# Attention by halves: the second half woven into the first half's gathers, with VectorE summing part of the gathered rows

## The chip, the cores and the metric

The kernel runs on one core of a Trainium2 chip. Its engines are TensorE (PE in the profile, with its weight loads as PEld), VectorE (DVE), ScalarE (ACT), GpSimd (POOL) and SyncE (SP), each with a queue of its own that it works off in order; they wait for each other through semaphores. The metric is the device time of one execution in microseconds. All data is fp32.

## What is computed

One decoder layer for 1024 tokens of width 1024. Cut to what matters:

```
h = x @ w_in                      # q, k, v of 8 heads; p (4 x 128); gates (2 x 1024)
# differential attention, causal with ALiBi, per head, blocks of 128 queries
a = softmax(q1 k1' s + bias) - lam * softmax(q2 k2' s + bias)
o = rms_norm(a @ v) * (1 - lam_init)
pm = (windowed means of p, minus p) @ pool_w * pool_scale
merged = sigmoid(g_a) * (o @ w_attn_proj) + sigmoid(g_p) * (pm @ w_pool_proj)
y = layer_norm(alpha * x + merged @ w_out)
# PEER: per token 8 heads, top 16 of 16384 experts each
s = (y @ w_q) against sub_keys;  idx, gate = top 16 of the product keys, softmax
out = layer_norm(alpha * y + sum_e gate_e * gelu(u[idx_e] . y) * v[idx_e])
```

## The kernel before

The work has two builders, run one after the other. `build_attention` computes attention for all 1024 tokens: per head the projections of q, k and v over two chunks of 512 tokens (`project`, 24 matmuls of 128x512 each, since every product is made of three of a high and a low part, `split3`), and eight tiles of 128 queries with up to 1024 keys (`scores`, `logits`, exponent, `combine`, `turn`, `values`, then an RMS norm). Projections of the next head stand between the tiles of this one. The result goes to HBM (`o_scr`).

`build_rest` then runs a stage for each half g of the tokens (512 each): 20 units of 24 matmuls (4 for pooling, 16 gates), branch products (8 of 36 matmuls), the output product and first norm of 4 tiles, and the query products and key scores of 8 PEER heads (`stage(g)`). The PEER part walks over 8 tiles of 128 tokens with 128 slots each, 1024 slots in all. A slot is one expert for each of the 128 tokens: GpSimd gathers 128 rows of 2048 floats (u and v together, 1 MB) into one of 8 ring buffers (L953), VectorE multiplies u with y and sums to `dot` (`product`, L1436), ScalarE makes gelu, coefficient and a diagonal matrix of coefficients for two slots at a time (`coefficients`, L1118, L1122, L1128; 4 diagonals), and TensorE adds diagonal x v to the tile's sum in PSUM (`spread`, L1600: two fp32 matmuls of 512 columns, four weight loads). A gather waits until the row 8 slots back is summed. VectorE also searches the top 16 of the head two heads ahead (`retrieve`, spread over 16 slots) and does the tile's second norm (`norm_step`).

The order of each engine's queue is written out by hand: every engine has its own copy of the stage as a generator that yields a slot number before each item, and `woven` lets it advance after the slot's own work. Stage 0 has slots from -4000 on, so it comes before slot 0 but for the last score heads (`score_at`: 16h-69); stage 1 begins at slot 72 and ends with its score heads at slot 560. An item at slot s stands in an engine's queue behind that engine's work for slot s. The second half's scores are needed from slot 480 on.

## Time and profile before

| | |
|---|---|
| time, median of 3 runs (lowest, highest) | 3849.35 us (3846.76 to 3849.93) |
| the profiled execution's own time | 3843.72 us |
| its span | 3841.9 us |
| busy: PE, PEld, DVE, ACT, POOL | 3173.3, 1711.9, 2383.7, 1312.8, 1447.5 us |
| gathers (queue q0) | 1073.81 MB of 1203.34 MB |
| mean granted TensorE clock | 0.953 |

The span is that of the one profiled execution, from its first to its last instruction; the time is what a run takes by the device. Busy shares are averages over stages with different limits, so they have to be read stage by stage. Slot numbers are turned into times by counting VectorE's products: the one of slot 0 starts at 1045.9 us, of slot 512 at 2506.3 us, of slot 1023 at 3825.2 us.

### The profile page before, as it was taken

The page shows a single profiled execution, that of the slowest core. Times are in us where ns is not written, and L with a number is a line of the kernel's source. Part 1 is how long each engine was busy: PE and PEld are TensorE (multiplying, and loading weights), DVE is VectorE, ACT ScalarE, POOL GpSimd, SP SyncE. Part 2 cuts the span into 40 slices and gives each one's busy share as a digit, 9 for nine tenths or more (in the row PEclk, how much of TensorE's full clock was granted, in tenths as well). Part 3 has the DMA queues.
Part 4 walks back from the last instruction along what each step waited for, and adds up shares of the span by engine and source line. Part 5 has one row for each costly group of instructions (what it writes and reads, how often), then busy time and mean ns, then how long its engine had stood idle before and what let it go on. Part 6 is the DMA issues. An engine that isn't in the chain of part 4 may idle for free.

```text
span 3841.9 us, 34099 instructions
## 1 busy us (share of the span) xinstructions
PE 3173.3 (83%) x9592; PEld 1711.9 (45%) x9592; DVE 2383.7 (62%) x5856; ACT 1312.8 (34%) x3737; POOL 1447.5 (38%) x1288
## 2 busy tenths in 40 slices
PE   7888886698899799978897889998777777777776
PEld 5767665577444355534443444443222222222222
DVE  4555555314366687767766676666666667667664
ACT  2333333322133345543333233333333333333332
POOL 2122210241044456545544344333444444344442
PEclk9989896899899999999998999999999999999999
DMA  2000000521599999999999899999999999999997
GB/s 84 17 23 22 22 11 4 226 75 65 186 409 421 418 393 413 420 407 408 406 388 398 337 387 420 420 421 421 417 420 416 414 415 417 416 413 414 418 418 328
DMA packets 190464, 1203.34 MB, mean 313 GB/s; under 512 B 21840, under 2 KB 30032, under 8 KB 58704
## 3 DMA queue, kind: packets, MB, share of 16 engines
q0 software_dynamic: 147456, 1073.81, 68.1%
q1 hardware_dynamic: 42112, 127.43, 8.9%
q8 instruction: 65, 1.06, 0.1%
q14 instruction: 111, 0.91, 0.1%
q10 hardware_dynamic: 720, 0.13, 0.0%
HBM read 1180.31 MB, written 20.97 MB: 313 GB/s over the span
## 4 chain that ended last, share of the span: by engine, by line
DMA 28%; PE 23%; DVE 7%; ACT 3%; issue 3%; POOL 1%; POOLq 0%; DVEq 0%
DMA ring<-uv,idx 27%; PE r_o L1600 18%; DVE ring L1436 5%; PE w_ps L1475 3%; PE w_ps L1586 1%; ACT diag L1128 1%; ACT gel L1118 1%; ACT coef L1122 0%; POOL ring L953 0%; ACT L1103 0%; DMA y_scr<-zn 0%; DVE wo L1244 0%; DVE gates L1240 0%; PE w_ps L1569 0%; DVE yn_e L1414 0%
## 5 line engine op out<-in xcount | busy, mean ns | idle before, releaser
L1600 PE MATMUL r_o<-ring,diag 128*128 128x512 f32 x4096 | 1958.6, 613 | 456.7 <-ACT diag L1128 456.2
L953 POOL DMA_INDIRECT ring<-uv,idx x1024 | 1147.7, 1121 | 1614.0 <-PE r_o L1600 1513.6
L1436 DVE CUSTOM_DVE_ANT_0 ring<-ring,ytok 128x1024 f32<-128x1024 f32 x1024 | 1295.3, 1266 | 681.4 <-DMA ring<-uv,idx 680.3
L1600 PEld LDWEIGHTS r_o<-ring,diag 128*128 128x128 f32 x4096 | 762.4, 193 | 1463.5 <-ACT diag L1128 730.8
L1118 ACT ACTIVATE gel<-dot 128x2 f32<-128x2 f32 x512 | 104.1, 203 | 1695.6 <-DVE dot L1436 1694.7
L1128 ACT ACTIVATE diag<-ident,coef 128x128 f32<-128x128 f32 x1024 | 348.0, 387 | 3.2 <-PE r_o L1600 3.1
L1475 PE MATMUL w_ps<-xh,wb 128*128 128x512 f32 x640 | 270.9, 473 | 37.6 <-POOL wb L926 37.2
L67 PE MATMUL j_ps<-xT_hi,wa 128*128 128x512 f32 x768 | 258.6, 409 | 18.6 <-DVE xT_lo L355 18.6
L1586 PE MATMUL w_ps<-yT,wq 128*128 128x512 f32 x512 | 257.0, 604 | 5.2 <-DMA wq<-wq 4.5
L1122 ACT ACTIVATE coef<-gel,gate 128x1 f32<-128x1 f32 x1024 | 245.9, 287 | 16.8
L250 POOL TENSOR_SCALAR st_a<-st_a 128x1 f32<-128x1 f32 x64 | 12.2, 191 | 489.5 <-ACT sq L305 489.5
L67 PEld LDWEIGHTS j_ps<-xT_hi,wa 128*128 128x128 f32 x768 | 149.9, 195 | 60.8 <-issue 20.6
L1475 PEld LDWEIGHTS w_ps<-xh,wb 128*128 128x128 f32 x640 | 122.4, 191 | 90.0 <-POOL wb L926 38.2
L317 ACT ACTIVATE e<-e,st_a 128x256 f32<-128x256 f32 (+7 forms) x128 | 98.3, 769 | 169.4 <-DVE st_a L431 169.4
L1586 PEld LDWEIGHTS w_ps<-yT,wq 128*128 128x128 f32 x512 | 98.8, 194 | 127.9 <-issue 122.2
L67 PE MATMUL j_ps<-xT_lo,wa 128*128 128x512 f32 x384 | 154.5, 402 | 0.0
L1475 PE MATMUL w_ps<-oh,wc 128*128 128x512 f32 x256 | 120.6, 506 | 22.2 <-POOL wc L932 20.9
L1475 PE MATMUL w_ps<-wo,mt 128*128 128x512 f32 x384 | 118.1, 449 | 15.9 <-DVE mt L1250 11.8
L67 PE MATMUL s_ps<-k,q 64*128 64x512 f32 (+2 forms) x576 | 109.6, 409 | 26.2 <-DVE st_a L426 26.2
L1475 PE MATMUL w_ps<-xl,wb 128*128 128x512 f32 x320 | 126.6, 396 | 0.0
L926 POOL TENSOR_TENSOR wb<-wb_raw,wb 128x1024 fp32r<-128x1024 f32 x40 | 97.7, 2445 | 69.5 <-ACT wb L977 69.1
L426 DVE CUSTOM_DVE_ANT_0 e<-s_ps,bias 128x512 f32<-128x512 f32 (+2 forms) x192 | 98.8, 553 | 7.3 <-DVE bias L414 2.7
(162 smaller groups left out, 3014.5 us busy)
## 6 DMA issues: line engine op xcount, KB each, us to landing
wb_raw<-w_in SPq DMA_DIRECT2D x40, 512.0 KB, 7.7
wq<-wq SPq DMA_DIRECT2D x32, 512.0 KB, 7.9
ring<-uv,idx POOLq DMA_INDIRECT x1024, 13.0
wa_raw<-w_in SPq DMA_DIRECT2D x24, 512.0 KB, 3.3
wc_raw<-w_branch SPq DMA_DIRECT2D x16, 768.0 KB, 8.6
wo_raw<-w_out SPq DMA_DIRECT2D x16, 512.0 KB, 15.7
s_scr<-s_out SPq DMA_DIRECT2D x16, 512.0 KB, 9.6
s<-s_scr SPq DMA_DIRECT2D x64, 128.0 KB, 10.3
```

Source lines behind the costliest of these rows:

```text
L67: ins = nc.tensor.matmul(out, l(lhs[a]), r(rhs[b]), start=first and n == 0, stop=last and n == 3 * len(pairs) - 1)
L317: nc.scalar.activation(e[:, wh, 0:KEYS[s]], e[:, wh, 0:KEYS[s]], ACT.Exp, bias=nmx[:, wh:wh + 1], accum_out=den[:, wh:wh + 1]).then_inc(e_ ...
L426: nc.vector.tensor_tensor_reduce(e[:, wh, c * HALF:c * HALF + n], s_ps[i % 3][:, 0:n], bias[:, start:start + n], SCALE, -3.0e38, ALU.add, ...
L926: nc.gpsimd.tensor_tensor(w[u % 2][1][:], w_raw[raw_buffer(i)[0]][:], w[u % 2][0][:].bitcast(F32), ALU.subtract).then_inc(w_split, 1)
L953: nc.gpsimd.indirect_dma_start(out=ring[t % RING][:], out_offset=None, in_=a["uv"], in_offset=bass.IndirectOffsetOnAxis(ap=idx[:, slot:slo ...
L1118: nc.scalar.activation(gel[:, slot:slot + GROUP], dot[:, slot:slot + GROUP], ACT.Gelu).then_inc(gelu_out, 1)
L1122: nc.scalar.activation(coef[:, slot + j:slot + j + 1], gel[:, slot + j:slot + j + 1], ACT.Copy, scale=gate[:, h, e:e + 1]).then_inc(coef_r ...
L1128: nc.scalar.activation(diag[(t + j) % DIAGS][:], ident[:], ACT.Copy, scale=coef[:, slot + j:slot + j + 1]).then_inc(diag_ready, 1)
L1436: nc.vector.tensor_tensor_reduce(ring[r][:, 0:D], ring[r][:, 0:D], ytok[n % 2][:], 1.0, 0.0, ALU.mult, ALU.add, dot[:, slot:slot + 1]).the ...
L1475: ins = nc.tensor.matmul(out, lhs[l], rhs[r], start=first and i == 0, stop=last and i == 2)
L1586: ins = nc.tensor.matmul(ps[hp % 2][:], wq[hp % 2][:, c * P:(c + 1) * P], yT[:, c, :], start=c == 0, stop=c == DC - 1)
L1600: ins = nc.tensor.matmul(o_ps[n % 2][half][:], diag[t % DIAGS][:], ring[t % RING][:, D + half * HALF:D + (half + 1) * HALF], start=slot == ...
```

## The change

Both builders become one, `build`, with a stage for each half that holds its attention too.

Stage 0 (ahead of slot 0): 44 units of 24 matmuls for 512 tokens (4 pooling, then q, k, v of a head and two gates in turn, `SEQ`), and between them 32 attention steps (8 heads x 4 query tiles, at most 512 keys) at 6 slots each, with q, k, v as plain fp32. Keys and values of the first half go to HBM and come back for the second. Branches, output, norm and scores follow as before; the score heads are at 14h-69.

Stage 1 begins at slot 57: its 44 units, branches and output products are plain fp32 (8 matmuls a unit in place of 24; no high and low copies by ScalarE, GpSimd and VectorE), units 0 to 6 at slots 69 to 97, then 37 units and 32 attention steps at slots 99 + 6k over the first half's 512 keys (chunk c = 0) and up to 512 of its own (c = 1), branches from 304, output and norm from 379, scores from 443. Its gates go through HBM. One PSUM bank serves its units.

In slots 99 to 303, of the slots 24 to 123 of each tile, every odd row is summed by VectorE in place of TensorE (`by_vector`, `add_row`: z += coef x v, 128x1024), from 304 to 442 every fourth. These slots have no `spread` and no diagonal. The second norm's steps move from slots 30, 42 and 44 to 18, 26 and 28, ScalarE's part from 34 to 20 and GpSimd's from 26 to 20, and z is laid down as alpha x y at slot 22 in tiles with such rows.

The diff, cut to its core:

```diff
-BASES = (-4000, 72)
+BASES = (-4000, 57)
+STEP = 6
+NSTEP = H * GT
+T_U = LAND
+T_A = T_U + 4 * (NP + 3) + 2
+T_B, BRANCH_LEN = T_A + 205, 9
+T_N, NORM_LEN = T_B + BRANCH_LEN * DC + 3, 12
+HEAD_LEN = (14, 16)
+SCORES_AT = (-69, 443)
+DO_LOGIT = (1, 1)
+DO_EXP = (3, 5)
+DO_MIX = (5, 6)
+DO_TURN = (8, 7)
+DO_VALUES = (11, 11)
+DO_OSB = (12, 12)
+DO_SQUARE = (13, 13)
+DO_ROOT = (15, 15)
+DO_ON = (17, 17)
+DO_OT = (22, 22)
+def unit_at(g, i):
+    if i < NP + 3:
+        return BASES[g] + T_U + 4 * i
+    i -= NP + 3
+    head, j = (i // 5, i % 5) if i < 5 * (H - 1) else (H - 1, i - 5 * (H - 1) + 5)
+    return BASES[g] + T_A + GT * STEP * head + (0, 4, 8, 14, 18, 2, 6)[j]
+def by_vector(t):
+    if not 24 <= t % SLOTS < SLOTS - 4 or t % 2 == 0:
+        return False
+    return step_at(1, 0) <= t < branch_at(1, 0) or (branch_at(1, 0) <= t < score_at(1, 0) and t % 4 == 1)
...
     @block.scalar
+        def exponents(g):
+            for k in range(NSTEP):
+                m = NSTEP * g + k
+                n = g * HALF + keys_of(g, k, g)
+                yield step_at(g, k) + DO_EXP[g]
+                act.wait_ge(mx_ready, m + 1)
+                for wh in range(2):
+                    nc.scalar.activation(e[g][k % 2][:, wh, 0:n], e[g][k % 2][:, wh, 0:n], ACT.Exp,
+                                         bias=nmx[:, wh:wh + 1], accum_out=den[:, wh:wh + 1]).then_inc(e_ready, 1)
...
             for j in range(GROUP):
-                act.wait_ge(coef_ready, t + j + 1)
+                if by_vector(t + j):
+                    continue
...
     @block.vector
+        def logits(g):
+            for k in range(NSTEP):
...
+                for c in range(g + 1):
+                    n = keys_of(g, k, c)
+                    for wh in range(2):
+                        i = score_no(g, k, c, wh)
+                        yield step_at(g, k) + DO_LOGIT[g] + (2 * c + wh if g else 0)
...
+                        dve.wait_ge(s_ready, i + 1)
...
+                nc.vector.tensor_reduce(nmx, mx.rearrange("p (w c) -> p w c", w=2)[:, :, 0:g + 1], AX.X, ALU.max,
+                                        negate=True).then_inc(mx_ready, 1)
+                yield step_at(g, k) + DO_MIX[g]
...
+                dve.wait_ge(e_ready, 2 * m + 2)
...
+        def outputs(g):
+            for k in range(NSTEP):
+                m = NSTEP * g + k
+                yield step_at(g, k) + DO_OSB[g]
+                dve.wait_ge(o_done, m + 1)
...
+        def transposed(g):
+            for k in range(NSTEP):
+                m = NSTEP * g + k
+                yield step_at(g, k) + DO_OT[g] + 1
+                dve.wait_ge(on_turned, m + 1)
...
+        def add_row(t):
+            n, slot = t // SLOTS, t % SLOTS
+            dve.wait_ge(coef_ready, t + 1)
+            dve.wait_ge(z_based, BASED.index(n) + 1)
+            if DVE_SUMS[t] > 1:
+                dve.wait_ge(vsummed, DVE_SUMS[t] - 1)
+            nc.vector.scalar_tensor_tensor(z[:], ring[t % RING][:, D:], coef[:, slot:slot + 1], z[:], ALU.mult,
+                                           ALU.add).then_inc(vsummed, 1)
...
-            if slot == 30:
+            if slot == 18:
                 shift(n)
-            if slot == 42:
+            if slot == 26:
                 gain(n)
-            if slot == 44:
+            if slot == 28:
                 offset(n)
...
                 product(n, slot)
+                t = SLOTS * n + slot
+                if t >= 2 and by_vector(t - 2):
+                    add_row(t - 2)
+                if slot == 22 and n in BASED:
+                    lay_base(n)
...
     @block.tensor
+                for c in range(DC):
+                    yield unit_at(g, i) + c // 3
...
+                        ins = nc.tensor.matmul(bank[:], w_raw[1][i % 3][:, c, :], x_raw[1][:, c, :], start=c == 0,
+                                               stop=c == DC - 1)
...
+        def scores(g):
...
+                for c in range(g + 1):
+                    yield step_at(g, k) + 2 * c
...
+                    for wh in range(2):
+                        rows = slice(wh * DH, (wh + 1) * DH)
+                        nc.tensor.matmul(score_bank(g, wh)[:, 0:n], q[g][h % 2][rows, qs], source[rows, 0:n], start=True,
+                                         stop=True).then_inc(s_ready, 1)
...
+                for c in range(g + 1):
+                    yield step_at(g, k) + DO_TURN[g] + 2 * c
...
+                yield step_at(g, k) + DO_VALUES[g]
...
+                yield step_at(g, k) + DO_OT[g]
...
+        def stage(g):
+            return merged(units(g), pooling(g), scores(g), turns(g), values(g), outs(g), rest(g))
...
         for n in range(TT):
             for slot in range(SLOTS):
-                spread(n, slot)
+                if not by_vector(SLOTS * n + slot):
+                    spread(n, slot)
                 advance(SLOTS * n + slot)
```

`merged` takes the items of several such streams in order of their slots, the earlier named stream first where two are equal. `step_at(g, k)` is BASES + T_A + 6k, `branch_at` and `norm_at` likewise from T_B and T_N, `keys_of` the keys of a chunk: 512 for the old ones, 128 to 512 for a tile's own.

## Rows read from the trace of the kernel before

**Rows 1.** the page, part 2: GB/s in 40 slices of 96 us

```profile
GB/s 84 17 23 22 22 11 4 226 75 65 186 409 421 418 393 413 420 407 408 406 388 398 337 387 420 420 421 421 417 420 416 414 415 417 416 413 414 418 418 328
```

**Rows 2.** windows, VectorE's products (L1436) alone: span, length, busy (count), clock, DMA

```profile
1045.00:1218.10 173.10, 78.80 (x129) 0.99 0.95 388
1760.00:2028.80 268.80, 129.95 (x192) 0.96 0.99 403
2134.00:2330.00 196.00, 78.18 (x128) 0.96 0.95 371
2330.00:2597.00 267.00, 118.30 (x192) 1.00 1.01 420
2684.00:3826.00 1142.00, 551.60 (x895) 0.99 1.00 414
```

**Rows 3.** windows, all engines: PE, PEld, DVE, ACT, POOL busy, clock, DMA share, GB/s

```profile
744.00:826.70 82.70, 78.05 (x336) 64.10 (x336) 4.37 (x4) 26.43 (x34) 33.01 (x14) 0.98 0.20 64
2684.00:3826.00 1142.00, 839.89 (x1792) 326.55 (x1790) 769.73 (x1936) 361.02 (x1222) 469.21 (x445) 0.99 1.00 414
```

**Rows 4.** timeline: first matmul, first branch product, the way to slot 0

```profile
15.61 0.29 PEld L67 LDWEIGHTS j_ps<-xT_hi,wa 128*128 128x128 f32 x1 [15.61 <-issue]
...
828.41 0.29 PEld L1475 LDWEIGHTS w_ps<-oh,wc 128*128 128x128 f32 x1 [6.78 <-issue]
...
1045.34 0.36 DVE L1375 RECIPROCAL esum<-esum 128x1 f32<-128x1 f32 x2 [8.56 <-ACT gate L1103]
...
1045.88 1.22 DVE L1436 CUSTOM_DVE_ANT_0 ring<-ring,ytok 128x1024 f32<-128x1024 f32 x1
```

**Rows 5.** timeline, TensorE's weight loads: fp32 512 columns, fp32 128 columns, transposes

```profile
997.08 0.19 PEld L1586 LDWEIGHTS w_ps<-yT,wq 128*128 128x128 f32 x1 [0.24 <-issue]
997.51 0.19 PEld L1586 LDWEIGHTS w_ps<-yT,wq 128*128 128x128 f32 x1 [0.24 <-issue]
...
1003.52 0.86 PEld L1569 LDWEIGHTS w_ps<-kT,qT 128*128 128x128 f32 x7 [0.24 <-issue]
...
934.13 1.02 PEld L1540 LDWEIGHTS w_ps<-ident,zn 128*128 128x128 f32 x8
```

**Rows 6.** groups by form, 0 to 565 us: busy us, mean ns

```profile
L426 DVE CUSTOM_DVE_ANT_0 e<-s_ps,bias 128x512 f32<-128x512 f32 x78 | 51.9, 684 | 0.0
...
L317 ACT ACTIVATE e<-e,st_a 128x768 f32<-128x768 f32 x14 | 13.0, 931 | 20.0 <-DVE st_a L431 20.0
...
L444 DVE SCALAR_TENSOR_TENSOR a<-e,st_a 128x1024 f32<-128x1024 f32 x6 | 7.7, 1284 | 0.2
...
L444 DVE SCALAR_TENSOR_TENSOR a<-e,st_a 128x768 f32<-128x768 f32 x6 | 6.1, 1018 | 0.2
...
L442 DVE TENSOR_SCALAR e<-e,st_a 128x768 f32<-128x768 f32 x6 | 3.7, 621 | 0.2
```

**Rows 7.** timeline, one pair of slots in the last stretch

```profile
2906.66 1.22 DVE L1436 CUSTOM_DVE_ANT_0 ring<-ring,ytok 128x1024 f32<-128x1024 f32 x1 [0.91 <-DMA ring<-uv,idx]
...
2907.93 0.20 ACT L1118 ACTIVATE gel<-dot 128x2 f32<-128x2 f32 x1 [3.66 <-DVE dot L1436]
...
2908.56 0.68 ACT L1128 ACTIVATE diag<-ident,coef 128x128 f32<-128x128 f32 x2
2908.99 0.30 PEld L1600 LDWEIGHTS r_o<-ring,diag 128*128 128x128 f32 x2 [2.09 <-ACT diag L1128]
```

**Rows 8.** timeline, ScalarE: exponent's table between two coefficient groups

```profile
2924.15 1.28 ACT L1103 ACT_TABLE_LOAD   x1
2925.44 0.22 ACT L1103 ACTIVATE gate<-gate 128x16 f32<-128x16 f32 x1
```

**Rows 9.** VectorE's waits, 2060 to 2260 us: total us, times, longest

```profile
DVE mt L1250 <- ACT mt L1052: 16.0, 3, 8.6
DVE st_c L1283 <- POOL st_c L938: 14.3, 3, 6.2
DVE zn L1269 <- PE w_ps L1540: 11.6, 2, 5.9
```

More of the change, by code:

```diff
@@ L43 @@
 KB = 1024
-class Place:
-    def __init__(self, nc):
-        self.nc = nc
-    def __call__(self, name, kib, shape, dtype=F32):
-        return self.nc.alloc_sbuf_tensor_at(name, shape, dtype, offset=int(BASE + kib * KB))
-BASE = 16512
-def split3(nc, out, lhs, rhs, pairs, first=True, last=True, before=None):
-    n = 0
-    for i, (l, r) in enumerate(pairs):
-        if before:
-            before(i)
-        for a, b in ((0, 0), (0, 1), (1, 0)):
-            ins = nc.tensor.matmul(out, l(lhs[a]), r(rhs[b]), start=first and n == 0,
-                                   stop=last and n == 3 * len(pairs) - 1)
-            n += 1
-    return ins
@@ L635, in woven, with turn_no, keys_of, merged @@
+def turn_no(g, k, c):
+    return k if g == 0 else NSTEP + 2 * k + c
+def keys_of(g, k, c):
+    return HALF if c < g else (k % GT + 1) * P
+def merged(*streams):
+    heads = [[next(stream, None), stream] for stream in streams]
+    while True:
+        live = [head for head in heads if head[0] is not None]
+        if not live:
+            return
+        head = min(live, key=lambda item: item[0])
+        yield head[0]
+        head[0] = next(head[1], None)
 def woven(stream):
@@ new lines, in rest @@
+            sp.wait_ge(unit, UNITS * (g + 1))
+            if g:
+                for r in range(2):
+                    sp.wait_ge(gate_saved[r], 16 * NGATE // 2)
+                for half in range(2):
+                    sp.dma_start(gates[1][:, DC * half:DC * (half + 1)],
+                                 g_scr[DC * half:DC * (half + 1)].rearrange("j p w -> p j w")).then_inc(gate_back, 16)
+                load_branch(1, 1)
+                yield step_at(g, NSTEP - 1) + DO_ON[g] + 2
+                sp.wait_ge(on_ready, NSTEP * (g + 1))
@@ L821, in stage @@
+            load_out(g)
             for n in range(2, DC):
@@ new lines, in units, with pooling @@
+                ins.then_inc(unit, 1)
+                if SEQ[i][0] == "v":
+                    yield unit_at(g, i) + 4
+                    pe.wait_ge(evac, u + 1)
+                    if i == NP + 2 and g == 0:
+                        pe.wait_ge(consts, 5)
+                    for b in range(GT):
+                        ins = nc.tensor.transpose(bank[:, b * P:(b + 1) * P], vT[g][:, b * P:(b + 1) * P], ident[:])
+                    ins.then_inc(v_turned, 1)
+        def pooling(g):
+            for i in range(NP):
+                b = NP * g + i
+                yield unit_at(g, i) + (7 if g else 9)
+                bank = ps[2 + b % 2]
@@ new lines, in outs @@
+        def outs(g):
+            for k in range(NSTEP):
+                m = NSTEP * g + k
+                yield step_at(g, k) + DO_OT[g]
+                pe.wait_ge(on_ready, m + 1)
+                if g == 0 and k:
+                    pe.wait_ge(o_ready, m)
+                if g:
+                    behind = min(k + 3, NSTEP - 1)
+                    pe.wait_ge(logit_done, score_no(1, behind, 1, 1) + 1)
+                nc.tensor.transpose(out_bank(g)[:, 0:P], on[:], ident[:]).then_inc(on_turned, 1)
```

1429 lines of the change are left out of this document (674 added, 755 removed).

## The prediction

> **What bounds the kernel now.** I read the page's slices first, then the stretches, then single instructions. The slices [rows 1] show two kernels in one: some 1000 us in which almost nothing is moved, then 2800 us at about 410 GB/s. The second part is the 1024 gathers of 1 MB. Counting VectorE's products in stretches [rows 2] gives its pace: the last stretch holds 448 of them (the count of a window is two per product) in 1142 us, 2.55 us a slot, with DMA share 1.00. There DMA is the bound: TensorE is busy for 840 of the 1142 us and VectorE for 770, which is 1.72 us a slot [rows 3]. Where the second half's stage is woven in, slots take 2.69 to 3.06 us [rows 2]. So the end is set by the time before slot 0 plus 1024 slots at the pace of whichever resource, or whichever chain of waits, is slowest in each stretch.
>
> **Part 1: the time before slot 0.** Before, slot 0 starts at 1045.9 [rows 4]: VectorE waited there for ScalarE's exponent, which stands in ScalarE's queue behind the first half's query products. From the first branch product (828.4) to it are 217.5 us [rows 4]. The change takes the projections and attention of the second half out of all that lies ahead. What is left:
> Projection units: 44 of 24 matmuls. 14 such units took 82.7 us [rows 3], 5.9 us each with the clock that was granted.
> Start: the first unit done at 26 us, an estimate: the first matmul stood at 15.6 us [rows 4], but the second weight block is now queued behind x, two branch blocks and the broadcast gains, and ScalarE waits for it within its x copies. Six more units 35, pooling and its waits 9: attention starts at 70.
> Attention, first half: per head 5 units, and on TensorE score pairs for 128 to 512 keys 2.15 us (a 512-column fp32 matmul is two loads 0.43 apart [rows 5], the two 64-row halves taken as running side by side), 10 transposes at 0.12, 10 value products at 0.24 [rows 5], the rest 0.9: 6.4 us. 37 units 218, 27.5 of 32 steps 44/0.93 = 47: 265. Then 4.5 steps with no units to hide behind, each a loop of logits, two exponents and the mix, 4.8 us: 22; the last chain 6; 4% for waits, 10. Branches start at 371 (bounds 345 and 405).
> From there 217.5 as before; 9 more because HEAD_LEN 14 puts 1.25 more query products (16 x 0.43 us each) ahead of slot 0; 8 for a halved clock after the quiet tail. Slot 0 at 606 (575 to 645) against 1045.9: a gain of 440.
>
> **Part 2: the slots.**
> Slots 0 to 57: rest of the first half's scores, 2.69 us as before [rows 2]: 153. Slots 57 to 99: 12 alone (31), then seven fp32 units of 16 loads x 0.43 = 6.9, 30 sums of 1.72 and pooling waits: 109. Together 140.
> Slots 304 to 379, branches: DMA 2.53 a slot plus 15 MB of weights and gates at 415 GB/s, 2.9; before 2.80 [rows 2]: 218. The VectorE rows (19 of 1.28 us) and the fp32 products fit beneath that.
> Slots 379 to 443, output and first norm: before 3.06 [rows 2]; the high and low copies of mt are gone, a gain, nine VectorE rows are new: 2.97, 190. Slots 443 to 580: 2.78 in the window from 2330 us [rows 2]: 378. 444 slots at 2.55: 1131. From the last product to the end as before: 17.
> The second norm at slots 8 to 28 costs nothing: the same instructions, hidden beneath the row's transfer; GpSimd, which runs up to eight gathers ahead, has its root done. With that cover gone it would be one wait of some 5 us in seven tiles, 35.
>
> Slots 99 to 304 hold 32 attention steps of the second half, six slots each, with 37 units. By busy time VectorE is the fullest: 205 x 1.72 = 353; 75 rows at 1.28 (a scalar_tensor_tensor of 1024 elements [rows 6]) = 96; per step, with 832 keys on average taken 6% above the 768 rows, four logits 2.5, scaling 0.66, mixing 1.08, small ones and copies 1.4, 5.8 in all: 186. Sum 635, 3.1 us a slot. TensorE: 37 x 6.9 + 32 x 3.8 + 130 x 1.72 = 600. DMA: 590. That is the lower bound.
> But the queues run in order, and now VectorE waits for TensorE in the middle of the slots. An even slot's sum can't start until VectorE has made the next, odd product: from the product's start to the sum's first load it is 2.33 us (2906.66 to 2908.99) [rows 7], and the sum itself takes 1.72. All attention work of that slot stands behind it in TensorE's queue, and VectorE's next product and row stand behind the attention item for which it waits. Per step there are three such turns:
> Old keys' logits to new keys' logits (from the product of slot +2 to that of +4): 2.33 + 1.72 + transposes 0.44 + unit parts, 3.4 on average (a third is six loads, 2.57) + scores 0.7 + logit 0.5 = 9.1.
> Slot +4 to +6: 2.33 + 1.72 + 0.28 + unit parts 2.57, 4.3, 4.3, 0 + transpose and its copy 0.7: 8.0 on average (5.4 by VectorE itself where there is no unit).
> Slot +6 to +8: ScalarE ends the coefficients 2.3 after the product's start [rows 7], loads the exponent's table 1.28 [rows 8], two exponents 2 x 0.98 [rows 6]: 5.6; the mix 2.1, osb 0.25, then product 1.15, search 0.5, logit 0.65: 10.4; a sigmoid with its own table or a copy stands ahead in half of them, and TensorE is late in one of four: 11.5.
> Sum 28.6 a step against 20 of VectorE's busy time. 32 steps 915; in slots 124 to 151 and 252 to 279 VectorE adds no rows and TensorE has twice the sums: 9.3 steps x 3.9 = 36; head 7 has few units, -18; 13 slots after, 39; clock at 0.965 on the 16 us of a step that are TensorE's, 13. I take 985 us, 4.8 us a slot. That such waits are real shows in the norm stretch of before: eight waits of VectorE for ScalarE, GpSimd and TensorE cost 41.9 us, 5.2 each [rows 9], in 200 us.
> TensorE's granted clock was 0.96 in the norm stretch with its waits and 0.99 in the steady one [rows 2]. The Trainium skill (TensorE: Matmul & The Clock Gate, HAM oscillation) says that bursts of matmuls parted by waits let the clock fall to half again and again. By that rule this stage, 60% busy with waits in each step, would be the place; it is case 4 below.
>
> Sum: 606 + 153 + 140 + 985 + 218 + 190 + 378 + 1131 + 17 = 3818 of span, against 3841.9; the execution's own time lies 1.8 above its span, the median of the runs 5.6 above that: 3825.
>
> **Rivals.**
> 1. The chain holds, at some 2.8 us lost in each of three turns a step: 3825, own range 3740 to 3900. The gain of 440 ahead of slot 0 is nearly all given back in slots 99 to 304, which took some 2.8 us each before. Chance 0.50 (0.30 faster by over 0.2%, 0.08 within 0.2%, 0.12 slower).
> 2. The offsets in slots and the ring of eight rows hide the turns wholly or for the most part. Wholly, the stage runs at VectorE's busy sum: 640 for 985, total 3480. With a third of each turn left, 32 x (20 + 3) + 39, it takes 775, total 3615, which I take for this case; up to 3740. For it: before, slots with units took 2.80 with few waits of VectorE. Against it: there VectorE needed nothing from TensorE within two slots, and rows that lie ready don't help an engine that stands still. Chance 0.25.
> 3. Slower: each turn costs what the norm stretch showed, 5.2 us for 2.8: 32 x (20 + 15.6) + 39 = 1180, total 4020. It decides from 3.1 us a turn (29.4 us a step, stage 1009 us). For it: those waits are measured; against it: there TensorE carried a backlog of sums, which it can't have here. Chance 0.18.
> 4. TensorE loses its clock in the stage: at 0.75 the 16 us become 21.3, 32 x 5.3 = 170 more: 3995. Against it: 0.96 in the norm stretch. Chance 0.07.
>
> **Numbers.** About 0.2% is what a measurement of this kernel can tell from no change. Faster 0.30 + 0.25 = 0.55; within 0.2% 0.08; slower 0.12 + 0.18 + 0.07 = 0.37. The range leaves out the lower third of case 2 (0.08), half of case 3 (0.09; by how long a turn is, it spreads over 3900 to 4100) and the upper half of case 4 (0.03): 3540 to 3960. The bounds of slot 0, 31 us earlier and 39 later, lie within it.
>
> **What would show it.** Right: the first product near 606; slots 99 to 304 at 4.6 to 5.0 us and near 220 GB/s of rows; VectorE's waits for ScalarE's exponent, TensorE's scores and transposes of some 3 us in each of 32 steps; no wait for the ring there; 2.55 a slot after slot 580. Wrong: that stage at 3.1 to 3.4 (case 2), PEclk below 0.9 in it (case 4), or a first product past 645. The forecast hangs most on the unit parts that stand in TensorE's queue ahead of scores, and on the first half's attention being bound by TensorE.

## The result: 4002 us, slower, and where the time went

The changed kernel takes 4002.11 us (median of 4 runs, 3997.57 to 4013.82) against 3848.06 for the kernel before (4 runs on the same chip): a ratio of 1.0406, 95% interval 1.0382 to 1.0429. Forecast were 3825 and a range up to 3960. The profiled execution took 4013.82 us with a span of 4012.0; it was the slowest of the four, 12 us above their median, so small differences of other kernels' stages against it can be off by that much.

First the pace, read as in [rows 2]: windows of the changed kernel from one product of VectorE to another, slots 0, 57, 99, 304, 379, 443, 580 and 1023 (products alone; columns: window, length, VectorE busy and count, two to a product, granted clock, DMA share, GB/s).

```profile
629.00:783.50 154.50, 70.17 (x115) 1.00 0.95 387
783.50:927.70 144.20, 51.62 (x84) 0.95 0.92 367
927.70:2043.20 1115.50, 251.41 (x410) 0.84 0.64 223
2043.20:2287.60 244.40, 91.88 (x150) 0.89 0.98 380
2287.60:2483.50 195.90, 78.42 (x128) 0.94 0.96 374
2483.50:2861.30 377.80, 169.22 (x274) 1.00 1.01 421
2861.30:3996.00 1134.70, 546.88 (x887) 0.99 1.00 413
```

| stretch | forecast us | measured us |
|---|---|---|
| to slot 0 | 606 | 629 |
| slots 0 to 57 | 153 | 154 |
| 57 to 99 | 140 | 144 |
| 99 to 304, attention of the second half | 985 | 1115 |
| 304 to 379 | 218 | 244 |
| 379 to 443 | 190 | 196 |
| 443 to 580 | 378 | 378 |
| 580 to 1023 and the end | 1131 + 17 | 1134 + 17 |

The gain ahead of slot 0 came: 1045.9 [rows 4] to 629.4, 416 us. Slots 99 to 304 took it back and more: 5.44 us a slot; the same 205 slots took 572 us before, 543 less. Of the 194 us by which the span of 4012 misses the 3818 of the sum, 130 lie in this stage, 26 in the branches, 23 before slot 0. The page shows it as a trough of granted clock and of bytes moved (40 slices of 100 us):

```profile
PEclk9998899999888778888788998999999999999999
...
GB/s 151 74 69 37 105 104 367 413 378 295 226 201 206 217 217 204 239 218 191 221 378 369 377 388 363 420 420 420 420 415 413 419 416 419 408 419 416 412 417 331
```

The same stage with all engines (PE, PEld, DVE, ACT, POOL busy, clock, DMA share, GB/s):

```profile
927.70:2043.20 1115.50, 803.69 (x2087) 367.02 (x2085) 599.07 (x1480) 397.91 (x912) 247.41 (x274) 0.84 0.64 223
```

VectorE's 599 us of work were forecast well (635), TensorE's were not: 804 us against 600. Waits of VectorE and of TensorE in this window (total us, times, longest):

```profile
DVE e L1025 <- PE w_ps L1436: 220.3, 46, 12.4
DVE st_a L1036 <- ACT e L723: 134.7, 32, 8.4
DVE o L1063 <- PE w_ps L1488: 128.5, 28, 8.8
DVE osb L1056 <- PE w_ps L1474: 21.3, 7, 5.0
```

```profile
PE r_o L1612 <- ACT diag L875: 311.4, 100, 7.0
```

VectorE waits for scores (L1436), exponents (L723) and turned outputs (L1488): the three turns of the forecast. TensorE waits only for the diagonals of the row sums, three times a step, 3.1 us each. **TensorE's busy time and this one wait are 803.7 + 311.4 = 1115.1 us, the whole stage.** Busy and idle time fill a stage for any engine; what the sum tells is that TensorE waits for nothing else. Whether its work is what the stage costs is for the experiments to show. One step shows how the two engines alternate (timeline: start, length, idle before it and what ended it; `ring` by DVE is a slot's product, L1612 a row's sum):

```profile
1301.10 1.22 DVE L1308 CUSTOM_DVE_ANT_0 ring<-ring,ytok 128x1024 f32<-128x1024 f32 x1
...
1303.41 0.50 PEld L1612 LDWEIGHTS r_o<-ring,diag 128*128 128x128 f32 x2 [3.18 <-ACT diag L875]
...
1304.43 0.34 PEld L1612 LDWEIGHTS r_o<-ring,diag 128*128 128x128 f32 x1 [0.52 <-issue]
...
1305.28 0.34 PEld L1612 LDWEIGHTS r_o<-ring,diag 128*128 128x128 f32 x1 [0.52 <-issue]
...
1308.87 0.17 DVE L1036 RECIPROCAL st_a<-st_a 128x2 f32<-128x2 f32 x1 [5.25 <-ACT e L723]
...
1315.72 0.30 PEld L1612 LDWEIGHTS r_o<-ring,diag 128*128 128x128 f32 x2 [4.57 <-ACT diag L875]
...
1316.26 0.19 PEld L1612 LDWEIGHTS r_o<-ring,diag 128*128 128x128 f32 x1 [0.24 <-issue]
...
1316.68 0.19 PEld L1612 LDWEIGHTS r_o<-ring,diag 128*128 128x128 f32 x1 [0.24 <-issue]
...
1319.00 0.33 PEld L1383 LDWEIGHTS w_ps<-x_raw,w_raw 128*128 128x128 f32 x1 [0.52 <-issue]
1319.85 0.33 PEld L1383 LDWEIGHTS w_ps<-x_raw,w_raw 128*128 128x128 f32 x1 [0.52 <-issue]
1320.53 0.19 PEld L1383 LDWEIGHTS w_ps<-x_raw,w_raw 128*128 128x128 f32 x1 [0.34 <-issue]
1320.96 0.19 PEld L1383 LDWEIGHTS w_ps<-x_raw,w_raw 128*128 128x128 f32 x1 [0.24 <-issue]
...
1325.22 0.69 DVE L1025 CUSTOM_DVE_ANT_0 e<-w_ps,bias 128x512 f32<-128x512 f32 x1 [6.98 <-PE w_ps L1436]
...
1328.16 0.50 PEld L1612 LDWEIGHTS r_o<-ring,diag 128*128 128x128 f32 x2 [3.80 <-ACT diag L875]
```

TensorE stands until 1303.41, 1315.72 and 1328.16, VectorE until 1308.87 and 1325.22: one works while the other waits. The sum at 1303.41 has its loads 0.85 us apart, that of 1.2 GHz; the one at 1315.72 has them 0.42 apart, that of 2.4 GHz, as in [rows 5]. Behind that second sum the level fell all the same: the unit's loads at 1319.00 and 1319.85 are 0.85 apart, those at 1320.53 and 1320.96 0.43 again.

### The profile page after: what moved, and what is told of

The parts are those of the page before. It is cut to its first block, busy times and chain, and to the rows that moved or that the text cites. A ratio compares the mean times of both kernels' runs of the same rounds, so it can differ in the third digit from the quotient of the medians.

```text
span 4012.0 us, 30358 instructions
## 1 busy us (share of the span) xinstructions
PE 3174.5 (79%) x8472; PEld 1523.7 (38%) x8472; DVE 2320.1 (58%) x5782; ACT 1321.1 (33%) x3652; POOL 1310.8 (33%) x1236
## 4 chain that ended last, share of the span: by engine, by line
PE 49%; DMA 26%; DVE 11%; ACT 7%; issue 5%; SPq 1%; POOL 0%; DVEq 0%; POOLq 0%; ACTq 0%
DMA ring<-uv,idx 23%; PE r_o L1612 22%; PE w_ps L1353 9%; PE w_ps L1383 7%; DVE ring L1308 6%; PE w_ps L1594 4%; ACT diag L875 2%; DMA w_raw<-w_in 1%; PE w_ps L1436 1%; DMA s<-s_scr 1%; ACT gel L862 1%; PE w_ps L1513 1%; ACT coef L866 1%; PE w_ps L1455 1%; PE w_ps L1474 1%
## 5 line engine op out<-in xcount | busy, mean ns | idle before, releaser
L1612 PE MATMUL r_o<-ring,diag 128*128 128x512 f32 x3684 | 1889.2, 650 | 720.0 <-ACT diag L875 719.7
L612 POOL DMA_INDIRECT ring<-uv,idx x1024 | 1101.6, 1076 | 2283.7 <-PE r_o L1612 1729.5
L1612 PEld LDWEIGHTS r_o<-ring,diag 128*128 128x128 f32 x3684 | 705.7, 202 | 1745.8 <-ACT diag L875 1034.4
L1383 PE MATMUL w_ps<-x_raw,w_raw 128*128 128x512 f32 x704 | 345.6, 627 | 2.7 <-DMA w_raw<-w_in 2.3
L1383 PEld LDWEIGHTS w_ps<-x_raw,w_raw 128*128 128x128 f32 x704 | 143.9, 210 | 178.6 <-issue 175.5
L1025 DVE CUSTOM_DVE_ANT_0 e<-w_ps,bias 128x512 f32<-128x512 f32 (+3 forms) x128 | 74.9, 585 | 220.4 <-PE w_ps L1436 220.3
L566 POOL TENSOR_TENSOR wb<-w_raw,wb 128x1024 fp32r<-128x1024 f32 x44 | 104.8, 2383 | 215.1 <-ACT wb L627 215.1
L737 ACT ACTIVATE aT<-w_ps 128x512 f32<-128x512 f32 (+2 forms) x96 | 46.6, 486 | 280.2 <-PE w_ps L1455 280.2
L1260 DVE SCALAR_TENSOR_TENSOR z_e<-ring,coef,z_e 128x1024 f32<-128x1024 f32 x103 | 131.9, 1281 | 0.0
L723 ACT ACTIVATE e<-e,st_a 128x128 f32<-128x128 f32 (+7 forms) x128 | 98.1, 767 | 10.1 <-DVE st_a L1030 9.5
```

Source lines behind the costliest of these rows:

```text
L566: nc.gpsimd.tensor_tensor(w[i % 2][1][:], w_raw[g][i % 4][:], w[i % 2][0][:].bitcast(F32), ALU.subtract).then_inc(w_split, 1)
L612: nc.gpsimd.indirect_dma_start(out=ring[t % RING][:], out_offset=None, in_=a["uv"], in_offset=bass.IndirectOffsetOnAxis(ap=idx[:, slot:slo ...
L723: nc.scalar.activation(e[g][k % 2][:, wh, 0:n], e[g][k % 2][:, wh, 0:n], ACT.Exp, bias=nmx[:, wh:wh + 1], accum_out=den[:, wh:wh + 1]).the ...
L1260: nc.vector.scalar_tensor_tensor(z[:], ring[t % RING][:, D:], coef[:, slot:slot + 1], z[:], ALU.mult, ALU.add).then_inc(vsummed, 1)
L1383: ins = nc.tensor.matmul(bank[:], w_raw[1][i % 3][:, c, :], x_raw[1][:, c, :], start=c == 0, stop=c == DC - 1)
L1612: ins = nc.tensor.matmul(o_ps[n % 2][half][:], diag[(u - 1) % DIAGS][:], ring[t % RING][:, D + half * HALF:D + (half + 1) * HALF], start=s ...
```

## Experiments

Theory A: the stage is a lockstep of VectorE and TensorE in order, and costs what stands between one handing-over and the next. Rivals: VectorE's load (B), the granted clock (C), TensorE's load (D). "Busy" is TensorE's, "at 1.2" what of it lies in the trace's records of the granted clock at the lower level (1.2 GHz), "idle" its waits for the diagonals, all in slots 99 to 304; the changed kernel stands first.

| run | time us | stage us | busy | at 1.2 | clock | idle |
|---|---|---|---|---|---|---|
| changed kernel | 4002 | 1115 | 804 | 311 | 0.84 | 311 |
| e1_order | 3821 | 934 | 731 | 142 | 0.90 | 203 |
| e3_tables | 4062 | 1177 | 804 | 312 | 0.82 | 373 |
| e9_exp | 4004 | 1118 | 782 | 266 | 0.86 | 335 |
| e12_exp_osb | 3989 | 1094 | 793 | 289 | 0.85 | 301 |
| e10_logits | 3757 | 858 | 704 | 119 | 0.91 | 120 (and 33 for VectorE) |
| e13_logits_exp | 3657 | 764 | 677 | 63 | 0.95 | 86 |
| e5_lag | 3631 | 738 | 670 | 44 | 0.96 | 48 (and 17 for ScalarE's copies) |
| e6_both | 3642 | 749 | 674 | 54 | 0.96 | 34 (and 40 for ScalarE's copies) |
| e8_lag_start | 3622 | 738 | 670 | 46 | 0.96 | 48 (and 17 for ScalarE's copies) |
| e11_warm | 3950 | 1069 | 811 | 182 | 0.90 | 257 |
| e4_units | 3838 | 955 | 616 | 316 | 0.81 | 339 |
| e2_norows | 4101 | 1187 | 899 | 249 | 0.89 | 286 |
| e7_lag_norows | 3718 | 807 | 780 | 20 | 0.99 | 22 |
| e14_rows | 3630 | 751 | 651 | 73 | 0.94 | 71 (and 25 for ScalarE's copies) |

Times are medians of 4 runs (e4_units: 10); the kernel before took 3843 to 3845 us beside them.

**The order in TensorE's queue (e1_order).**

```diff
         def stage(g):
+            if g:
+                return merged(scores(g), turns(g), values(g), outs(g), units(g), pooling(g), rest(g))
             return merged(units(g), pooling(g), scores(g), turns(g), values(g), outs(g), rest(g))
```

> The numbers here are of the changed kernel: 4002 us, slots 99 to 304 in 1115 us (32.6 us a step of 6 slots; VectorE busy 598 us and waiting about 502 us of it, TensorE busy 806 at a granted clock of 0.84). The edit puts the scores, turns, values and output turns of the second half ahead of the unit parts that share their slot in TensorE's queue; nothing is added or taken away. Theory A, that VectorE and TensorE take turns and each wait costs what stands between them in a queue: 7 of the 8 scores of four steps share their slot with two or three unit products of about 0.8 us, so about 4 us a step come off, slots 99 to 304 last 960 to 1030 us, the whole about 3850 to 3915. Rival B, that VectorE's own load sets the stage, rival C, that the granted clock does, and rival D, that TensorE's load does: the same work in another order, 3980 to 4020.

3820.68 us (ratio to the kernel before 0.9939, 0.9922 to 0.9956): 181 us less than the changed kernel from one line that adds no slot and takes no work away. B and D fall, and so does C in the form given above, in which the clock stays as it is. It is more than the 85 to 150 that A gave, and the table says why: 108 us of idle time went, and 73 us of busy time at the same number of matmuls, with the clock up from 0.84 to 0.90. With shorter waits the same work got faster too; what of that is the clock is worked out under e11_warm.

**Two slots between giver and taker (e5_lag), and both (e6_both).**

```diff
-DO_LOGIT = (1, 1)
-DO_EXP = (3, 5)
-DO_MIX = (5, 6)
-DO_TURN = (8, 7)
-DO_VALUES = (11, 11)
-DO_OSB = (12, 12)
-DO_SQUARE = (13, 13)
+DO_LOGIT = (1, 2)
+DO_EXP = (3, 4)
+DO_MIX = (5, 7)
+DO_TURN = (8, 8)
+DO_VALUES = (11, 12)
+DO_OSB = (12, 14)
+DO_SQUARE = (13, 14)
 DO_ROOT = (15, 15)
-DO_ON = (17, 17)
+DO_ON = (17, 18)
...
-                    yield step_at(g, k) + DO_TURN[g] + 1 + 2 * c
+                    yield step_at(g, k) + DO_TURN[g] + 1 + g + 2 * c
...
-                        yield step_at(g, k) + DO_LOGIT[g] + (2 * c + wh if g else 0)
+                        yield step_at(g, k) + DO_LOGIT[g] + (2 * c if g else 0)
...
-                yield step_at(g, k) + DO_OT[g] + 1
+                yield step_at(g, k) + DO_OT[g] + 1 + g
```

> The edit leaves all work and all waits of the changed kernel, and only moves slots of the second half's attention so that two slots lie between each result and its taker: new keys' scores still at 2, logits at 2 and 4 (both halves of the keys together), exponents at 4, mixing at 7, turns at 8 and 10, their copies at 10 and 12, values at 12, the copy of the output at 14, its norm at 14 to 18. Theory A (turns): most of the 502 us of VectorE's waits go, since the engine has two products of 2.2 us to do while it waits; slots 99 to 304 in 780 to 950 us, the whole 3670 to 3840. Rival B (VectorE's load): its 598 us of work are the same, and the stage stays within 30 us of 1115; the whole 3970 to 4030. Rival D (TensorE's load, 806 us at the clock of 0.84): a gain, but not below 900 us for the stage. Rival C (the clock): no change unless the granted clock rises by itself.

> Both edits at once: two slots between giver and taker, and attention's products ahead of unit parts in TensorE's queue. Theory A (turns): the waits that the two slots left over are shorter by up to a unit part, slots 99 to 304 in 720 to 880 us, the whole 3610 to 3770, at or below the run with the two slots alone. Rival D (TensorE's load): order alone adds nothing to the two slots, within 15 us of it. Rivals B and C: within 30 us of 4002.

e5_lag: 3631.48 us (0.9444, 0.9428 to 0.946), below both kernels and below A's own bounds: the stage took 738 us, against 780 to 950. Its windows (all engines) and TensorE's waits:

```profile
929.00:1667.40 738.40, 669.68 (x2088) 312.46 (x2087) 594.66 (x1480) 388.71 (x907) 293.21 (x275) 0.96 0.91 333
```

```profile
PE r_o L1612 <- ACT diag L875: 48.3, 35, 2.9
PE w_ps L1455 <- ACT aT L737: 16.7, 9, 3.5
PE w_ps L1383 <- ACT gate_out L653: 3.5, 2, 1.7
```

The same 2088 matmuls now take 670 us and not 804, and TensorE waits 68 us. 243 us of waits and 134 us of slower work make up the 377 us of difference. B, which kept the stage within 30 us of 1115, and D, which kept it above 900, are ruled out. e6_both took 3642.29 us (0.9475, 0.946 to 0.9491): with two slots between giver and taker the order gains nothing more and costs 11 us. That is inside D's 15 us and not A's "at or below": in this schedule TensorE is busy for 674 of 749 us, and its load sets most of the stage.

**Two more table loads ahead of the exponents' end (e3_tables).**

```diff
                 for wh in range(2):
+                    if g and wh:
+                        nc.scalar.activation(st_a[:, 24:25], mhalf_a, ACT.Gelu)
                     nc.scalar.activation(e[g][k % 2][:, wh, 0:n], e[g][k % 2][:, wh, 0:n], ACT.Exp,
```

> The edit adds to each of the 32 steps of the second half one Gelu of a single column between the two exponents, which forces two more table loads (1.29 us each by the row of before) at the place where VectorE waits for the exponents; nothing else changes. ScalarE is busy 400 of the stage's 1115 us, so it has room for it. Theory A (turns): 2.7 us a step stand on the path from logits to mixing and come in full, 85 to 95 us, the whole about 4090. Rivals B, C and D: the loads are hidden in ScalarE's idle time, within 15 us of 4002.

4061.87 us: 60 us more, where A gave 85 to 95 and the others nothing. VectorE's wait for the exponents grew by 94 us, from 134.7:

```profile
DVE st_a L1038 <- ACT e L725: 228.2, 32, 11.4
```

but only 62 us reached the stage, and those are exactly TensorE's added idle time (311 to 373) at the same 804 us of work. So the exponents' turn stands on the path only as far as TensorE runs out of work behind it.

**Time for the exponents alone (e9_exp), and for the output's copy too (e12_exp_osb).**

```diff
-DO_EXP = (3, 5)
-DO_MIX = (5, 6)
+DO_EXP = (3, 4)
+DO_MIX = (5, 7)
```

> One of the turns alone is given time: the exponents stand at 4 and not 5, the mixing at 7 and not 6. VectorE waits there 32 times for the exponents in the changed kernel, 135 us in all (4.2 us each). Theory A: with two products of VectorE between them that wait is gone, and nothing else gets longer; 80 to 135 us less, slots 99 to 304 in 980 to 1035 us, the whole 3865 to 3920. If the turns overlap each other (another form of A): the wait for the scores, 220 us before, grows by what this one loses, and the whole stays within 40 us of 4002.

```diff
-DO_OSB = (12, 12)
+DO_OSB = (12, 13)
```

on top of e9_exp's edit.

> The exponents at 4, the mixing at 7, as in the run that moved them alone and gained nothing; there VectorE's 32 waits for the exponents were replaced by 30 waits for the values' product (163 us), since the copy of the output of two steps before shares the slot of the old mixing. Now that copy too stands one slot later, at 13. Form A1 of theory A (two takers in one slot hid each other, and with both moved the wait is really gone): 90 to 150 us less than the changed kernel, the whole 3850 to 3910. Form A2 (whatever goes in one place comes back in the next, until the old and new keys' logits have more room): 3970 to 4010, with the time now in the waits for the scores and the turned output.

4003.53 and 3988.55 us: nothing, and 14 us (form A2; A1 falls). VectorE's largest waits in the stage, first of e9_exp, then of e12_exp_osb:

```profile
DVE e L1025 <- PE w_ps L1436: 211.1, 38, 12.5
DVE osb L1056 <- PE w_ps L1474: 163.4, 30, 8.8
DVE o L1063 <- PE w_ps L1488: 125.2, 29, 8.0
```

```profile
DVE e L1025 <- PE w_ps L1436: 350.3, 62, 11.1
DVE o L1063 <- PE w_ps L1488: 127.4, 27, 8.7
```

The wait for the exponents is gone from both lists, and its time is not. In e9_exp it stands at the copy of the output (L1056, waiting for the values), which shared the old mixing's slot and had been hidden behind it; with that moved as well, it stands at the scores. VectorE's waits sum to 490, 513 and 492 us in the changed kernel and these two. A wait of VectorE is only the place where it finds its giver not ready; taking away one place moved it to the next, while TensorE's busy time and waits together hardly changed (1115, 1117 and 1094 us). A as I had put it, a sum of VectorE's waits, falls here.

**Time for the logits (e10_logits), and for both (e13_logits_exp).**

```diff
-DO_LOGIT = (1, 1)
+DO_LOGIT = (1, 2)
...
-                        yield step_at(g, k) + DO_LOGIT[g] + (2 * c + wh if g else 0)
+                        yield step_at(g, k) + DO_LOGIT[g] + (2 * c if g else 0)
...
-                yield step_at(g, k) + DO_OT[g] + 1
+                yield step_at(g, k) + DO_OT[g] + 1 + g
```

> The other turn alone is given time: logits of the old keys both at 2 (before 1 and 2), of the new keys both at 4 (before 3 and 4), the take-over of the turned output one slot later; exponents and mixing stay at 5 and 6. VectorE waits there 46 times for scores, 220 us, and 27 times for the turned output, 126 us. Theory A: one to two thirds of these 346 us go, since only one slot is gained at each; 110 to 230 us less, the whole 3770 to 3890, and the wait for the exponents stays at 4 us a step. Rivals B, C and D: the same work, within 30 us of 4002.

3757.47 us (0.9772, 0.9756 to 0.9788), 245 us less; A gave 110 to 230. The first turn, from the product at slot +2 to that at +4, fell from 11.5 us on the mean of 32 steps to 6.0, and TensorE's idle time from 311 to 153 us:

```profile
PE r_o L1612 <- ACT diag L875: 119.5, 54, 6.4
PE w_ps L1436 <- DVE o L1063: 33.3, 16, 3.4
```

The edit moves the logits and the take-over of the turned output together; what each is worth alone wasn't run. e13_logits_exp adds e9's and e12's edits, which had gained 14 us at most:

> Logits at 2 and 4 as in the run that moved them alone (3757 us; slots 99 to 304 in 858), and in addition exponents at 4, mixing at 7, the copy of the output at 13, the move that gained nothing by itself. If the stage is TensorE's work plus what TensorE stands idle (152 us in the run with the logits alone, 79 of it in the slots behind the mixing): 50 to 80 us less, slots 99 to 304 in 780 to 810, the whole 3675 to 3710. If VectorE's waits are what adds up (155 us for the exponents there): 130 to 155 us less, the whole 3600 to 3630. If the exponents' turn never counts: within 15 us of 3757.

3657.34 us: 100 us less, more than the 50 to 80 given for TensorE's waits, and less than the 130 to 155 for VectorE's. The stage lost 94: 67 of TensorE's idle time (within the 79 it had at that place) and 27 of busy time, with the clock from 0.91 to 0.95; the expectation had left out the busy time. VectorE had waited 155 us for the exponents there, so its wait is the wrong measure here too. And the same edit is worth 14 us or 100, depending on what else holds TensorE's sequence.

**Filler for the clock (e11_warm).**

```diff
         def spread(n, slot):
             t = SLOTS * n + slot
             u = PE_SUMS[t]
+            if 99 <= t < 270 and t % 2 == 0 and slot >= 14:
+                pe.wait_ge(joined, 2 * n)
+                nc.tensor.matmul(o_ps[(n + 1) % 2][0][:], ident[:], x_raw[1][:, 1, :], start=True, stop=True)
```

> The edit adds 64 products of 128x512 (0.86 us each at a granted clock of 1, 55 us in all) to TensorE's queue, at even slots from 99 to 268, just ahead of the wait for VectorE's and ScalarE's coefficients, where TensorE stands idle 99 times for 309 us in the changed kernel. Their result goes to a bank that nobody reads. Rival C (the clock of 0.84 is a cause of its own): the granted clock rises to 0.88 or more, all other work of TensorE gets shorter, and the whole takes 20 to 80 us less in spite of the added work. Theory A without the clock: the clock stays or matters little, the products hide in the idle time, 0 to 55 us more.

3949.61 us, 52 us less for more work. (It is 71 products and not 64: the condition holds for 71 slots, and the trace has the 142 matmuls.) Groups of TensorE in the stage (busy us, mean ns), first the changed kernel, then with the filler (L1610):

```profile
L1612 PE MATMUL r_o<-ring,diag 128*128 128x512 f32 x537 | 380.4, 848 | 311.4 <-ACT diag L875 311.4
```

```profile
L1615 PE MATMUL r_o<-ring,diag 128*128 128x512 f32 x537 | 331.1, 749 | 256.6 <-ACT diag L875 256.5
L1610 PE MATMUL r_o<-x_raw,ident 128*128 128x512 f32 x142 | 77.6, 628 | 0.0
```

The granted clock rose from 0.84 to 0.90, and the row sums, which follow the waits, went from 848 to 749 ns a matmul (633 in e5_lag). Without the filler's 78 us TensorE was busy 733 us for 804: 70 us less for the same work. So the clock is a cause of its own, beside the turns.

The records of the clock settle how large it is. Work at 1.2 GHz takes twice its time at 2.4 (loads 0.85 and 0.42 us apart above), so half of the column "at 1.2" is what the clock cost. Taken off the busy time it leaves 648 us in the changed kernel and 648 in e5_lag, and 645 to 649 in seven others with the same products (e3, e6, e8, e9, e10, e12, e13); only e1_order keeps 12 us more, 660, for which I have no cause. The clock thus cost 155 us of TensorE's 804 in the changed kernel and 22 of 670 in e5_lag, and the difference, 133, is the 134 us of slower work. In the changed kernel the level fell 78 times in the stage, in e5_lag 10 times.

The rule that the forecast had weighed and given little is in the Trainium skill (TensorE: Matmul & The Clock Gate, HAM oscillation): waits for DMA between bursts of matmuls let the clock fall, and every burst starts at half of it. This trace, where the waits are for other engines, agrees in part. Of TensorE's 101 waits in the stage 37 ended at the lower level, as at 1303.41 above; after 46 more the level fell within 2 us of the restart, as after 1315.72; with 18 it did neither.

**What the work in the queue weighs (e4_units, e2_norows, e7_lag_norows).**

```diff
                         if i == 0:
                             pe.wait_ge(x_in[c], 32)
+                        if i >= NP + 3 and c % 4:
+                            continue
                         ins = nc.tensor.matmul(bank[:], w_raw[1][i % 3][:, c, :], x_raw[1][:, c, :], start=c == 0,
-                                               stop=c == DC - 1)
+                                               stop=c == DC - (4 if i >= NP + 3 else 1))
```

> Leaves out a part of the computation: 37 of the second half's 44 projection units make 2 of their 8 products (the evacuations and all waits stay). It takes 222 products of about 0.86 us, 190 us or more of TensorE's 806, and most of what stands ahead of scores, turns and values in its queue. Theory A (turns, what stands in the queue counts): the same kind of gain as the order alone gave (181 us) or a little more, 3790 to 3850. Rival D (TensorE's load counts): no more than the gain of the order alone is to be had from the order, and here 190 us and more, 3750 to 3815. With the clock falling further for want of work (0.80 or less): less than 130 us, above 3870.

3837.55 us, within A's 3790 to 3850 and outside D's. The kernel leaves out a part of the computation, so this is a measure and no version. 188 us of busy time less, 28 us of idle time more, the clock down to 0.81: the stage 161 shorter. So these products counted nearly in full, though TensorE is busy for only 72% of the stage in the changed kernel and 65% here. They stand in the queue among the scores, turns and values; of the 78 us that e11_warm puts ahead of TensorE's waits, 54 came out of its idle time. Other products than the units' weren't taken out.

```diff
 def by_vector(t):
-    if not 24 <= t % SLOTS < SLOTS - 4 or t % 2 == 0:
-        return False
-    return step_at(1, 0) <= t < branch_at(1, 0) or (branch_at(1, 0) <= t < score_at(1, 0) and t % 4 == 1)
+    return False
```

> The edit takes all rows from VectorE: TensorE sums every one of them, as in the kernel before. Rival B (VectorE's load sets the stage): 75 rows of 1.28 us fewer in slots 99 to 304, so the whole at about 3905. Theory A (turns): a row sum of VectorE lies where it would wait anyway, and the sum that TensorE makes instead (1.3 us busy, 1.7 with its loads) stands ahead of the scores for which VectorE waits; in the changed kernel the slots in which VectorE sums nothing are the slower ones (5.82 and 6.08 us against 5.32 and 5.61), so 60 to 95 us more, the whole 4050 to 4100. Rival D (TensorE's load): 75 sums of 1.7 us more, up to 4130.

4100.77 us, 99 more, at the upper end of A and also inside D's "up to 4130", which this run can't tell apart: 90 us off VectorE (599 to 509) bought nothing. In the profiled executions TensorE had 96 us more work and 25 less idle time, and the stage is those 71 us longer; ten more came in the branches.

> On top of the two slots between giver and taker, TensorE sums every row. With the two slots the stage took 738 us, VectorE busy 595, TensorE 669 and waiting some 75: it is near TensorE's load. If TensorE's load is the bound there: 75 sums of 1.3 to 1.7 us more, 95 to 130 us, slots 99 to 304 in 830 to 870, the whole 3730 to 3770. If VectorE's load is: up to 96 us less, 3540 to 3600. If still waits: within 30 us of 3631.

The same edit on top of e5_lag's. 3717.74 us, 86 more than e5_lag, a little less than was given for TensorE's load: 68 in the stage, where TensorE is now busy 780 of 807 us at a clock of 0.99, and 22 in the branches. VectorE's rows are worth some 90 us in either schedule; B is wrong in both.

**Towards a better version (e8_lag_start on top of e5_lag, e14_rows on top of e8_lag_start).**

```diff
                              a["xT"][c * P:(c + 1) * P, g * W:(g + 1) * W]).then_inc(x_in[c], 16)
+            if g == 0:
+                yield BASES[0] + 0.6
             sp.dma_start(pw_raw[g][:], a["pool_w"]).then_inc(pw_in, 16)
```

> On top of the two slots, SyncE loads the first weight blocks ahead of the pooling weights, branch blocks and gains at the start. In the changed kernel TensorE waits from 16.8 to 25.2 us for the second weight block's low part. If that start is on the path to slot 0: 5 to 12 us less than with the two slots alone, slot 0 at 620 to 628, the whole 3619 to 3627. If what follows (the pooling, the vector loads) absorbs it: within 3 us of 3631.

3622.26 us (0.942, 0.9405 to 0.9436): the fastest, 5.8% below the kernel before; slot 0 at 625.7 us for 633.6. TensorE's wait for the second unit's products, 8.0 us in the changed kernel, is 1.3 there. Slot 0 lay between 628.6 and 635.9 in all kernels with the old start and at 625.7 and 621.4 in the two with the new one, so the start is on the path; by the medians it is worth 9 us.

```diff
-    if not 24 <= t % SLOTS < SLOTS - 4 or t % 2 == 0:
+    if not 24 <= t % SLOTS < SLOTS - 4 or (t % 2 == 0 and (t % 8 != 2 or not step_at(1, 0) <= t < branch_at(1, 0))):
```

> On top of the two slots and the reordered first loads (3622 us): VectorE sums some 15 more rows in slots 99 to 304 (every eighth slot in addition), 1.28 us each, and TensorE 15 fewer, 2.0 us each there (134 rows in 270 us). If TensorE's load sets the stage now (670 us busy and 68 idle of 738): 15 to 30 us less, the whole 3592 to 3607. If VectorE's (593 busy, 140 waiting): up to 19 us more, 3622 to 3641.

3629.78 us, 8 more, for 19 rows moved (the expectation counted 15). TensorE's busy time fell by 19 us (670 to 651) and VectorE's rose by 21, but the stage went from 738 to 751: TensorE's waits rose by 32 us, for diagonals (48 to 71) and for the copies of the turned weights (17 to 25). The measure "TensorE's work" has its end here. A share of rows between none (e7_lag_norows) and the changed kernel's wasn't run.

## Why the forecast was wrong, point by point

**Before slot 0**: 606 forecast, 629 measured. Attention started at 76 us for 70: TensorE got one unit's first products at 14.95 and then waited 8 us:

```profile
25.18 0.29 PEld L1353 LDWEIGHTS w_ps<-xh,wb 128*128 128x128 f32 x1 [8.03 <-DVE xl L934]
```

The late second weight block that the forecast named is part of it, as e8_lag_start shows. Branches started at 414.5, not 371 and not even 405. The step that failed was "4% for waits, 10 us": in the attention of the first half TensorE waited 35 us for ScalarE's copy of the turned weights (from 70 to 390 us; it was busy for 277 us from 76 to 390, at a clock of 0.94, where the forecast had 265):

```profile
L1474 PE MATMUL r_o<-v,aT 128*128 128x128 f32 x142 | 26.6, 329 | 34.6 <-ACT aT L737 34.6
```

From the branches to slot 0 it was 215 us as before, so the 17 us added for the longer score heads and the halved clock don't show. The errors cancelled in part, and 629 lies near 606 by that luck.

**Slots 0 to 99 and 443 to the end**: right to within 4 us each, and the second norm at its new slots cost nothing that can be seen. Slots 379 to 443 ran at 3.06 us a slot, just as before; the gain from the missing copies wasn't there. Some of the forecast's sums don't come out as printed, by 2 or 3 us each: TensorE's attention per head is 6.65 us by its terms and not 6.4, branches start at 373 and not 371, and 137 slots at 2.78 are 381 us and not 378.

**Slots 99 to 304**: the mechanism was right, three turns a step, the size of its terms not. Means over the 32 steps, forecast and measured: slot +2 to +4 9.1 and 11.5 us; +4 to +6 8.0 and 9.1; +6 to +8 11.5 and 12.6; together 28.6 and 33.2. Idle time wasn't it: forecast were 985 us with 600 of TensorE's work in it, so some 385 without, and measured 311. The term mis-sized is TensorE's work in the turns. It had been set at 600 us for the whole stage, and only as a bound that the chain exceeds; it was 804, and by e4_units what is taken from it comes off the stage nearly in full. At full clock it would have been 648 (above), so 48 us of work were missing, and 155 came from the clock. The missing work shows in e5_lag by groups, which overlap each other somewhat: a row's sum 2.0 us for 1.72 (134 of them in 270.8 us), a unit 7.3 for 6.9, and above all the attention's own products, 173 us for the 122 of 32 steps at 3.8.

**"Clock at 0.965 on the 16 us of a step that are TensorE's, 13" is the step that failed**: the clock was 0.84 and cost 155 us. Even by the forecast's own reckoning for case 4, 16 us a step at a clock of 0.84 are 3.0 us more each, 98 in all and not 13; the rest is that TensorE had 648 us of work there and not 16 x 32 = 512, and that the lower level fell on busy stretches above all: TensorE was busy for 311 of the 358 us that it lasted.

**Rivals.** Case 1 had its mechanism and missed its own range (3740 to 3900) by 102 us. Case 3 gave nearly the right time (4020, stage 1180) for another reason: it priced the wait of a turn at 5.2 us of VectorE's; VectorE's waits were indeed about that long (490 us over 32 steps, 15.3 a step for its 15.6), but e9_exp and e12_exp_osb show that a single one of them taken away doesn't shorten the stage. Its total is near by chance: its stage is 65 us too long, and the other stretches came out longer than forecast by about as much. Case 4, the clock, was a true cause with too small a chance (0.07); its argument against, 0.96 in the norm stretch [rows 2], came from a stretch where TensorE waited for diagonals 13 times in 202 us (slots 379 to 443 of the kernel before, 2113.4 to 2315.3 us), 13% of the time:

```profile
PE r_o L1600 <- ACT diag L1128: 27.1, 13, 4.6
```

In the changed kernel it stood idle three times in 33 us, 28% of the time. Cases 1 and 4 were set up as alternatives, and both happened: the lockstep makes the pauses with which the clock fell. e5_lag landed near case 2, 3631 for "3615", but as another kernel, with the stage 37 us shorter than that case's and the rest 53 us longer, so it says nothing for the forecast.

**Branches**: 218 forecast, 244 measured at a DMA share of 0.98. The sum behind it, 2.53 us a slot and 15 MB at 415 GB/s, gives 226 and not 218 if it is worked out in full, and the stage moved 380 GB/s and not 415. VectorE waited 28 us there for the pooled half of the branch products and 25 for the attention's, and TensorE 45 us for diagonals (32 in the kernel before). In all variants this stretch took 228 to 262 us. How much of the rest is the ring filling up again after the stage before wasn't tested.

## What to carry to other kernels

When two engines with queues in order hand results to each other inside one slot, count every instruction of either engine that stands between two handing-overs, whatever the engine's busy share: TensorE was busy for 72% of this stage, and 188 us of products taken out of its queue made it 161 us shorter. An engine's busy time and waits always add up to the stage, so the sum alone names no culprit; VectorE's long waits looked like the cost as well. What tells them apart is a run that gives one taker more time. Where another wait takes over (exponents and mixing, 14 us at most), the wait was only the place where the engine stood; where the stage shrinks (logits and the turned output, 258 us), the turn was on the path; two slots between every giver and taker gave 377 us. The pauses of a lockstep can lower the granted clock too, so both costs belong in one case and not in two.

## What was new about the hardware

TensorE's busy time for the same 2087 matmuls (to within the odd record) ran from 670 us at a granted clock of 0.96 to 804 at 0.84, with nothing changed but their order and its waits, and in nine kernels what remains after taking off half of the busy time at the lower level is the same to within 5 us. With waits of some 3 us, three in 33 us, the level fell 78 times in 1115 us. 142 matmuls that nobody needs (71 products), placed ahead of those waits, made the kernel 52 us faster. And two more table loads of 1.28 us in each of 32 exponents' paths cost 60 of the 82 us that the 64 loads last.
